# A hybrid decoder layer: the short convolution moved beside the arrival of x and the q/k/v blocks

## What was changed

One list of events (a plan) is made first, and all engines go through it in the same order. Chunks 0 and 1 of the convolution run in turn with the blocks of x, then chunks 2 to 7 in turn with the 52 q/k/v items, and then attention with no convolution left. C, y and the gate have one buffer each, and c, h, z_b and b one PSUM bank each; q/k/v has three banks and one for the turns. The scores have one pair of banks where they had two, and the fill of z_a stands between the two halves of the scores. Square roots with reciprocals become Ln and Exp with scale -0.5. The silu of z_b becomes Exp, Ln and Exp on ScalarE and a product with z_b on VectorE. The rotary table is multiplied by the head norm's weight item by item on GpSimd. The number of buffers for x goes from three to four, that of the wide q/k/v weights from three to two.

```diff
+QLAG = 4
+PRE_J, Q_J = 2, 8
+ITEMS = ([(j, t) for t in range(5) for j in range(PRE_J)] + [(j, t) for j in range(PRE_J, 8) for t in range(5)])
+K_PRE, K_Q = PRE_J * 5, Q_J * 5
+Q_FULL_TILES = 21
...
+def make_plan():
...
+    for k in range(K_PRE):
+        for e in range(4):
+            conv(k, e)
+            if e % 2 and x < NX:
+                add("X", x)
+                x += 1
...
+    for k in range(K_PRE, K_Q):
+        for e in range(4):
+            conv(k, e)
+            full += 0.25 if ITEMS[k][1] else 0.05
+            while t < NQ + QLAG and load < total * full / Q_FULL_TILES:
+                add("Q", t)
+                load += weight[t]
...
+    k, e = K_Q, 0
+    for i in range(-LEAD, NS + 2):
+        add("S0", i)
+        add("F", i)
+        add("S1", i)
+        add("PV", i - 1)
+        n = 0
+        while k < NB and n < 2:
+            conv(k, e)
...
+        add("T", i - 1)
...
+        def conv_bank(k, e):
+            return (6, 7, 0, 1)[e] if k < K_Q else (6, 7, 6, 7)[e]
+        XT_BANK, Q_BANK, QT_BANK = (4, 5), (2, 3, 5), 4
+        SC, PVO, ZA_BANK, OT_BANK = pair[0], pair[1], 4, 5
@@ def tensor_program(e):
...
+                elif ev[0] == "B" and ev[1] < NB:
...
+                    if ty == 0:
+                        if k < K_PRE:
+                            e.wait_ge(s_xev, 2 + 4 * t)
+                        if k > 0:
+                            e.wait_ge(s_cev, k)
...
+                    elif ty == 1:
+                        if k > 0:
+                            e.wait_ge(s_u, k)
...
+                        elif k > 0:
+                            e.wait_ge(s_g, k)
...
+                        elif k > 0:
+                            e.wait_ge(s_y3, k)
...
+                elif ev[0] in ("S0", "S1") and 0 <= ev[1] < NS:
...
+                        e.wait_ge(s_exp, 2 * i + kb)
...
+                elif ev[0] == "F" and fill_of(ev[1]) is not None:
+                    f = fill_of(ev[1])
+                    if f >= 1:
+                        e.wait_ge(s_zg, f)
...
+                elif ev[0] == "T" and 0 <= ev[1] < NS:
+                    i = ev[1]
+                    e.wait_ge(s_on, i + 1)
@@ def scalar_program(e):
...
-                e.activation(out=rsx[i % 2][:], in_=ssx[i % 2][:], func=AF.Sqrt, bias=EPS, scale=1.0 / D).then_inc(s_xrt, 1)
+                e.activation(out=rsx[i % 2][:], in_=ssx[i % 2][:], func=AF.Ln, bias=EPS, scale=1.0 / D).then_inc(s_xln, 1)
+                e.wait_ge(s_xln, i + 1)
+                e.activation(out=rsx[i % 2][:], in_=rsx[i % 2][:], func=AF.Exp, scale=-0.5).then_inc(s_xrt, 1)
...
+                    if k < K_Q:
+                        e.activation(out=gbuf[:, 0:w], in_=z, func=AF.Exp, scale=-1.0).then_inc(s_e1, 1)
+                        e.wait_ge(s_e1, k + 1)
+                        e.activation(out=gbuf[:, 0:w], in_=gbuf[:, 0:w], func=AF.Ln, bias=1.0).then_inc(s_e2, 1)
+                        e.wait_ge(s_e2, k + 1)
+                        e.activation(out=gbuf[:, 0:w], in_=gbuf[:, 0:w], func=AF.Exp, scale=-1.0).then_inc(s_sz, 1)
@@ def vector_program(e):
...
+                elif ev[0] == "S0":
+                    i = ev[1]
...
+                    n = i - 2
+                    if 0 <= n < NS:
...
+                        e.wait_ge(s_atr, n + 1)
...
+                            e.tensor_tensor(out=qT[:, 4 * gp:4 * gp + 4, ucol(u)], in0=tp,
+                                            in1=za[half % 2][:, 4 * gp:4 * gp + 4, zc:zc + 128],
+                                            op=ALU.mult).then_inc(s_gate, 1)
+                    f = fill_of(i - 1)
+                    if f is not None:
+                        e.wait_ge(s_th, f + 1)
...
+                        e.scalar_tensor_tensor(out=dst, in0=th[:], scalar=1.0, in1=bank(ZA_BANK), op0=ALU.add,
+                                               op1=ALU.mult).then_inc(s_zg, 1)
+                elif ev[0] == "S1" and 0 <= ev[1] < NS:
+                    mask_scores(ev[1], 0)
+                elif ev[0] == "PV" and 0 <= ev[1] < NS:
...
+                elif ev[0] == "T" and 0 <= ev[1] + 1 < NS:
+                    mask_scores(ev[1] + 1, 1)
```

More of the change, by code:

```diff
@@ L47, in fill_of, with add, conv @@
     return f if 0 <= f < NF else None
+def make_plan():
+    plan = []
+    due = []
+    def add(*ev):
+        plan.append(ev)
+        for d in list(due):
+            d[0] -= 1
+            if d[0] <= 0:
+                due.remove(d)
+                plan.append(d[1])
+    def conv(k, e):
+        add("B", k, e)
+        if k < NB and ITEMS[k][1] == 4:
+            ch = 4 * ITEMS[k][0] + e + RING
+            due.append([2, ("W", ch)])
+    for ch in range(RING):
+        plan.append(("W", ch))
+    add("X", 0)
+    add("X", 1)
+    x = 2
+    for k in range(K_PRE):
[4 more added lines that the diff above has]
+                x += 1
+                if x in (8, 10):
+                    add("L", "wq%d" % (x // 2 - 4))
+    add("L", "masks")
+    t, load, full = 0, 0.0, 0
+    weight = [1.7 if q[0] == "kv" else 2.75 for q in QITEMS] + [1.0] * QLAG
+    total = sum(weight)
+    for k in range(K_PRE, K_Q):
[5 more added lines that the diff above has]
+                load += weight[t]
+                if t == NX:
+                    add("L", "wq2")
+                elif t == NX + 18:
+                    add("L", "wza1")
+                elif t == NQ:
+                    add("L", "wza0")
+                elif t == NQ + QLAG - 1:
+                    add("L", "cache")
+                t += 1
+    k, e = K_Q, 0
[7 more added lines that the diff above has]
+            conv(k, e)
+            n += 1 if ITEMS[k][1] == 0 else 2
+            k, e = (k, e + 1) if e < 3 else (k + 1, 0)
+        if k == NB and e < 4 and n == 0:
+            conv(NB, e)
+            e += 1
+        add("T", i - 1)
+    add("L", "wo")
+    for d in due:
+        plan.append(d[1])
+    plan += [("W", ch) for ch in range(32 + RING, 64)]
+    return plan
 def build_program():
@@ L130, in build_program @@
         ring = [sb("ring%d" % i, 129216 + 2048 * i, [128, 8, 128], BF16) for i in range(RING)]
[L132 to L137, removed]
+        xbuf = [sb("xbuf%d" % i, 80384 + 4096 * i, [128, D]) for i in range(4)]
+        xnb = [sb("xnb%d" % i, 96768 + 2048 * i, [128, D], BF16) for i in range(2)]
+        nwb = sb("nwb", 100864, [128, D])
+        cbuf = sb("cbuf", R1, [128, 520])
+        ybuf = sb("ybuf", R1 + 2080, [128, 512])
+        gbuf = sb("gbuf", R1 + 4128, [128, 512])
+        ubuf = [sb("ubuf%d" % i, R1 + 6176 + 2080 * i, [128, 514]) for i in range(3)]
+        us = [sb("us%d" % i, R1 + 12416 + 640 * i, [128, 16, 10]) for i in range(2)]
+        cso = stT
+        wqkv = [sb("wqkv%d" % i, R2 + 8192 * i, [128, 8, 512], BF16) for i in range(2)]
+        rot = sb("rot", R2 + 16384, [128, NU, 2, 64])
+        QO = R2 + 25600
         sq = [sb("sq%d" % i, QO + 2048 * i, [128, 512]) for i in range(2)]
@@ L281, in tensor_program @@
             e.wait_ge(d_id, 16)
[L283 to L288, removed]
+            for ev in plan:
+                if ev[0] == "X":
+                    i = ev[1]
+                    e.wait_ge(s_xn, i + 1)
+                    if i >= 2:
+                        e.wait_ge(s_xev, i - 1)
+                    tp = bank_bf(XT_BANK[i % 2], 8)
@@ L302, in tensor_program @@
[L302 to L325, removed]
-                        e.wait_ge(s_qev, NQ)
[L327 to L356, removed]
-                                    r = slice(64 * g2, 64 * g2 + 64)
-                                    ins = e.matmul(sc[:, g2, s * 32:(s + 1) * 32], lhsT=ckT[r, gp, s, :],
-                                                   rhs=qT[r, 4 * gp:4 * gp + 4, 2048 + 8 * s:2056 + 8 * s],
-                                                   start=True, stop=True)
-                        else:
-                            ku = u if kb == 1 else (HALO if u == 0 else u - 1)
+                elif ev[0] == "B" and ev[1] < NB:
+                    _, k, ty = ev
+                    j, t = ITEMS[k]
+                    c0, w, wh = TILES[t]
+                    ch = 4 * j + ty
+                    if t == 0:
+                        e.wait_ge(d_ring[ch % RING], 16 * (ch // RING + 1))
+                    if ty == 0:
[3 more added lines that the diff above has]
+                            e.wait_ge(s_cev, k)
+                            if k >= K_Q:
+                                e.wait_ge(s_g, k)
+                    elif ty == 1:
+                        if k > 0:
+                            e.wait_ge(s_u, k)
+                            if k >= K_Q:
+                                e.wait_ge(s_y3, k)
+                    elif ty == 2:
+                        if k >= K_Q:
+                            e.wait_ge(s_cev, k + 1)
+                        elif k > 0:
+                            e.wait_ge(s_g, k)
+                    else:
+                        if k >= K_Q:
```

(253 more changed lines are left out.)

581 lines of the change are left out of this document (231 added, 350 removed).

## The computation

```python
xn = _rms_norm(h, norm_w)
p = jnp.einsum('ntd,de->nte', xn, w_in)              # 1024 -> 8704 columns
q, k, v, z_a, b, c, hc, z_b, g_a, g_b = jnp.split(p, ...)
q = _rope(_rms_norm(q, q_norm_w), pos)               # 16 heads of 64
k = _rope(_rms_norm(k, k_norm_w), pos)               # 4 heads of 64
o_a = attend(q, k, v, sinks)                         # window of 128, sinks
u = c * hc
o_b = b * _causal_conv(u, conv_w)                    # 3 taps
br_a = (o_a * silu(z_a)) @ w_proj_a
br_b = (o_b * silu(z_b)) @ w_proj_b
mixed = sigmoid(g_a) * br_a + sigmoid(g_b) * br_b
y = h + mixed @ w_out
```

## Baseline

| stretch (us) | stage | PE busy | DVE busy | ACT busy | POOL busy |
|---|---|---|---|---|---|
| 0 to 60 | x arrives | 20.6 | 21.2 | 24.0 | 18.6 |
| 60 to 105 | x and k/v | 30.3 | 33.9 | 34.5 | 11.8 |
| 105 to 260 | q, start of the convolution | 90.0 | 104.0 | 47.9 | 75.2 |
| 260 to 480 | convolution | 218.8 | 118.0 | 62.8 | 15.4 |
| 500 to 660 | attention, start of the gated projections | 127.3 | 121.3 | 86.1 | 1.1 |
| 660 to 880 | gated projections | 218.8 | 67.4 | 39.8 | 12.7 |
| 880 to 945 | output projection | 60.7 | 24.9 | 0.6 | 0.0 |

### One profiled run, no edit

How to read it: one execution, slowest core, us unless ns; L and a number is a source line. 1 busy time by engine, 2 the same in 40 slices (tenths; PEclk the granted TensorE clock), 3 DMA queues, 4 the chain that set the end, 5 groups by cost and what they waited for, 6 DMA issues and landing times.

```text
span 945.2 us, 15647 instructions; the slowest of 8 cores (935.3 to 945.2 us)
## 1 busy us (share of the span) xinstructions
PE 780.3 (83%) x5045; PEld 404.4 (43%) x5112; DVE 497.9 (53%) x900; ACT 302.7 (32%) x567; POOL 136.4 (14%) x146
## 2 busy tenths in 40 slices
PE   1366755565699999999978888868999999999998
PEld 1133322222344444444445555544444444444443
DVE  1367777777455555555537888873332223322333
ACT  3467533323222222222326656551111111112000
POOL 1522354544300000000000000000000000000000
PEclk9789999999799999999999999987999999999999
DMA  7456242900539122311230000042220223200694
GB/s 187 112 150 174 42 68 45 45 7 1 84 45 184 35 45 45 46 18 28 46 52 2 2 1 2 2 80 77 45 39 11 42 45 45 43 4 1 224 312 154
DMA packets 32655, 61.17 MB, mean 65 GB/s; under 512 B 12160, under 2 KB 13056, under 8 KB 32000
## 3 DMA queue, kind: packets, MB, share of 16 engines
q0 software_dynamic: 20304, 26.39, 20.3%
q1 hardware_dynamic: 12272, 33.79, 11.3%
HBM read 76.97 MB, written 13.51 MB: 96 GB/s over the span
## 4 chain that ended last, share of the span: by engine, by line
PE 61%; DVE 11%; issue 9%; POOL 8%; ACT 4%; DMA 4%; DVEq 1%; SPq 1%; ACTq 0%; POOLq 0%
PE p_pair L433 25%; PE p_pair L338 25%; POOL s_tS L819 7%; PE p_pair L446 6%; ACT s_PT L545 3%; DVE s_qn L607 3%; DVE s_onb L742 2%; DMA s_xbuf<-xin 2%; DMA s_stT<-state_t 2%; PE p_pair L412 1%; PE p_pair L403 1%; PE p_pair L365 1%; DVE s_xnb L572 1%; DVE s_rq L603 1%; PE p_pair L314 1%
## 5 line engine op out<-in xcount | busy, mean ns | idle before, releaser
L338 PE MATMUL p_pair<-s_xnT,s_ring 128*128 128x512 bf16 (+2 forms) x1256 | 236.2, 349 | 2.1 <-ACT s_qT L476 0.8
L338 PEld LDWEIGHTS p_pair<-s_xnT,s_ring 128*128 128x128 bf16 x1280 | 116.3, 99 | 121.8 <-issue 1.3
L433 PE MATMUL p_pair<-s_xnT,s_ring 128*128 128x512 bf16 (+1 forms) x616 | 130.0, 350 | 2.6 <-DVE s_qT L708 1.1
L314 PE MATMUL p_pair<-s_wqkv,s_xnT 128*128 128x512 bf16 x402 | 104.2, 401 | 6.8 <-DMA s_wqkv<-w_qkv 5.6
L433 PEld LDWEIGHTS p_pair<-s_xnT,s_ring 128*128 128x128 bf16 x640 | 58.9, 100 | 62.4 <-issue 3.0
L403 PE MATMUL p_pair<-s_xnT,s_wza 128*128 128x256 bf16 (+1 forms) x576 | 66.5, 271 | 20.3 <-DVE s_za L723 15.1
L300 PE MATMUL p_pair<-s_ident,s_qb 128*128 128x128 bf16 x172 | 18.8, 225 | 63.4 <-DVE s_qb L595 62.3
L757 DVE TENSOR_TENSOR s_m<-s_sgb,p_pair 128x512 f32<-128x512 f32 (+1 forms) x40 | 24.3, 608 | 87.9 <-PE p_pair L433 87.3
L545 ACT ACTIVATE s_PT<-p_pair 128x1024 bf16<-128x1024 f32 x66 | 64.1, 1021 | 17.4 <-PE p_pair L365 17.4
L819 POOL TENSOR_TENSOR s_tS<-s_qn,s_tabq 128x512 f32<-128x512 f32 x34 | 59.8, 1757 | 64.8 <-DVE s_qn L607 64.8
L433 PE MATMUL p_pair<-s_obT,s_ring 128*128 128x512 bf16 (+1 forms) x320 | 65.8, 349 | 0.0
(11 more groups left out here) (90 smaller groups left out, 878.0 us busy)
## 6 DMA issues: line engine op xcount, KB each, us to landing
s_xbuf<-xin SPq DMA_DIRECT2D x18, 512.0 KB, 6.5
s_xo<-xin SPq DMA_DIRECT2D x17, 512.0 KB, 6.5
y<-s_xo SPq DMA_DIRECT2D x34, 256.0 KB, 4.2
s_ring<-w_b POOLq DMA_DIRECT2D x32, 256.0 KB, 4.6
s_ring<-w_g POOLq DMA_DIRECT2D x32, 256.0 KB, 4.7
s_wqkv<-w_qkv POOLq DMA_DIRECT2D x6, 512.0 KB, 11.0
s_wza<-w_za POOLq DMA_DIRECT2D x8, 256.0 KB, 9.0
s_wo<-w_o POOLq DMA_DIRECT2D x2, 1024.0 KB, 11.5
```

The lines of the kernel that those rows point to most:

```text
L314: ins = e.matmul(bank(n % 4), lhsT=xnT[:, k, ucol(u)], rhs=wqkv[w][:, k, :], start=(k == 0), stop=(k == 7))
L338: ins = e.matmul(o, lhsT=ring[ch % RING][:, k, :], rhs=xnT[:, k, c0:c0 + width], start=(k == 0), stop=(k == 7))
L433: ins = e.matmul(o, lhsT=ring[ch % RING][:, k, :], rhs=src[:, k, c0:c0 + w], start=(k == 0), stop=(k == 7))
```

## Expected

It took the merged front as mostly TensorE work (some 285 of 308 us) and attention as a loop through four engines: 949.8 - 62 + 70, a little more for the loop's longer start, gives 960 us, range 938 to 982.

## Measured

New time over old: 1.0933, so slower.

The changed kernel takes 1.0933 times as long (95% interval 1.0907 to 1.0959): its undisturbed runs took 1,037.31 and 1,039.31 us against 949.85 us; two runs near 1,099 us, with one die disturbed, are left out. The profiled execution took 1,037.31 us, the span of its slowest core is 1,035.9 us (945.2 before), and the mean granted TensorE clock fell from 0.969 to 0.878, alike on all eight cores (0.876 to 0.879).

The account below looks back on a forecast made before the run.

Parts of the forecast that it names:

- The loop of attention: Attention: fill ahead of P·V uncovers the normalisation, a step goes from 4.18 to about 6.6 us, 70 us lost over 29 steps.
- The clock: Attention's TensorE matmuls: the forecast gave no term for a change of granted clock in the reordered loop.
- The front: Merged stages ahead of attention: x ends at 115 us, the rest takes 308, about 423 against 485: 62 us saved.
- The other side: Merged stage with TensorE full, x not stretched: 392 us, 93 saved, loop gives back 70, time 927 us; faster 0.25.

## Review

### Why the prediction was right in direction and wrong in size

The main cause of the slowdown is attention's new order together with the TensorE clock that it loses: the stretch from the first z_a fill to the gated projections went from 158 to 290 us. With matmuls put into TensorE's waits, and nothing else touched, it was 237.5 us; with the old order and the second pair of score banks it was 158.8. So the clock is some 52 us of the 132, the order (with the lost pair of banks) 79, and the merged front, which is the x, q/k/v and convolution work ahead of attention, gives back 40: 40 forward, 132 back, about 91 us of span lost.

The forecast was 960 us: 949.8, less 62 for the merged front, plus 70 for attention. The measured terms are 40, 79 and a third one, 52, that was not in it.

*The loop of attention: right.* I argued that with the fill (the z_a projection's matmuls) ahead of P·V (the probabilities times V) the normalisation of the output is no longer covered, that one z_a bank makes the next fill wait for VectorE's gate behind the turn (the transposes of the output), and that a step goes from 4.18 to 6.6 us, 70 us in all. With matmuls put into the waits, so at full clock, a step took 6.51 us and the stretch was 79 us longer than before. (I took both halves of the scores at 0.48 us; the trace has 0.60, which moves the step by 0.06.) Moving the fill alone back behind P·V took the kernel to 927.5 us; it is the order, and not the lost score banks, that counts. Putting the banks back as well gained only 18.6 us more.

*The clock: the step that failed.* I carried the fill's 1.91 us, measured at full clock, into a loop in which by the same sum TensorE waits 3 us of every 6.6, and gave the clock no term. The changed kernel's granted clock in attention was 0.65 on average, and 0.50 (1.2 GHz) during the fill itself; the fill took 3.4 to 3.6 us, the step 8.46 on average. Filling the waits with matmuls that nobody reads brought the clock to 0.98 and the kernel from about 1,038 to 983.9 us. The Trainium skill, "TensorE: Matmul & The Clock Gate", Part 1, says the same of cause and effect: throttled is the default state, and activity releases it. This case agrees: 0.65 in the stretch with TensorE's waits empty, 0.98 with matmuls in them. The kernel before had shown the effect too, in the last steps of its attention, which have no fill: between 630 and 643 us TensorE was busy 6.83 of 13 us and its granted clock was 0.50. The forecast made no use of that row.

*The front: right mechanism, 22 us too optimistic.* I put the saving at 62 us; it was 40. Two sizes in that sum were wrong. I had two chunks of the convolution done beside x by 115 us. The last block of x was in at 114 us, but 64 of the 320 matmuls of these two chunks came only behind it, in this row of the chain of waits:

```profile
114.34 16.11 PE p_pair L428 x72
```

By the count that is some 14 us (64 of the 72). The stretch from there to the first fill took 331 us where I had said 308. TensorE was busy in it for 305 us where I had said 285, and waited 26 where my sum left 23: the miss is in the busy time. Besides the 14 us, the clock has a part here too: it fell to 0.50 in short pieces, mostly behind waits (mean 0.95), and cost about 11 us, an estimate from busy time and granted clock in pieces of 1 us. Together these are 5 us more than the 20 that were missing, so my 285 was itself about that much too high.

The cosine product of VectorE, 64.5 us in all where it took 31.3, was a term that I left at its old duration. In the changed kernel GpSimd's sine product starts first, and the cosine product, 0.69 us before, takes 1.76. But VectorE was as loaded as I had assumed (157 of 175 us between 235 and 410 us), and TensorE's waits for VectorE come to 18 us in the whole stretch. What this collision costs the front is not isolated: moving one instruction so that it struck the rotary sum instead raised VectorE's busy time by 13 us, TensorE's waits by 14 and the whole by 13 to 15. No run took the collision away. The Trainium skill, "SBUF — State Buffer", "SBUF: two separate sides", describes such a lock: a VectorE operation with two SBUF inputs and a GpSimd operation that reads SBUF exclude each other, and the one that starts first keeps the ports for its whole instruction. The durations here agree with it, 1.75 or 1.76 us for whichever VectorE operation ran into the sine product.

*The other side*, 927 us by a front with TensorE full that ends at 392 us, did not come about: the first fill came at 445.5, and TensorE was busy 305 of the 331 us before it.

### What to carry to other kernels

When a reordering puts waits into a loop of TensorE, price its matmuls at both clock levels: here the fill's 1.91 us, read from a loop at full clock, became 3.4 to 3.6 us in one whose waits had grown to 1.70 and 1.28 us a step. Work whose result is needed only later, as the fill's is, belongs where another engine still works on TensorE's last result: here that place was worth 110 of the 132 us. A merged front and a reordered attention are two changes: with attention put back as it was, this kernel took 0.9542 times as long as before, and the new attention cost all of that and more. And when work is to run beside an arrival, count what can start only after the last block has come: here a fifth of the two chunks.

### What the runs showed of the hardware

That TensorE may be granted the half clock in the part of a loop where it works and the full one where it waits: 0.50 through most of the fill, 0.85 to 1.00 in the wait ahead of the turn. That added matmuls can make a kernel faster, by 54 to 57 us here, without a change to any wait. And that a VectorE operation on two SBUF operands goes from 0.69 to 1.76 us when a GpSimd operation on SBUF starts just ahead of it, while the one that starts first keeps its time (0.69 us on VectorE with GpSimd at 1.79, or 1.46 on GpSimd).
